# The present token's tap of the q, k, v convolution computed by VectorE from the copied row

### Which function is being tuned?

```python
h = rmsnorm(x, pre_mix_norm_w) * (1.0 + sc_m) + sh_m
proj = h @ w_in
qkv, z, a, b, s_b, s_c, s_h = jnp.split(proj, SPLIT_OFFSETS, axis=-1)
qkv = jax.nn.silu(causal_depthwise_conv(qkv, dn_conv_w))      # width 4
q, k, v = ...                                                 # 4 heads x 128
o = gated_delta_rule_chunked(l2norm(q), l2norm(k), v, g, beta)
o_dn = rmsnorm(o, dn_norm_w) * silu(z)
y_sc = s_b * causal_depthwise_conv(s_c * s_h, sc_conv_w)      # width 3
x = x + g_m * rmsnorm(concat([o_dn, y_sc]) @ w_out)
x = x + g_f * rmsnorm(square(relu(h2 @ w_ff1)) @ w_ff2)
```

### Which lines change?

VectorE now multiplies the present token's tap into `acc` from the row `pre`, as a tensor_scalar ahead of its three other taps, and waits for its end before the first of them. The wait for a free accumulator goes with it from ScalarE to VectorE. ScalarE only copies the bank, and PE's wait for the bank is on that copy.

```diff
@@ -672,7 +672,7 @@
                     return pbanks[n % 2]
                 was, j, at = RING_USER[n - 2]
                 if was == "q":
-                    pe.wait_ge(tap_act, j + 1)
+                    pe.wait_ge(pre_act, j + 1)
                 elif was == "z":
                     pe.wait_ge(zg_dve, j + 1)
                 elif was == "sc":
@@ -1006,10 +1006,6 @@
                         act.wait_ge(ring_pe, ring_done(kind, idx, 0))
                         pre_free(act, "q", idx)
                         act.copy(out=pre[:, 3:3 + GTOK], in_=ps).then_inc(pre_act, 1)
-                        acc_free(act, "q", idx)
-                        if idx == 0:
-                            act.wait_ge(cact_dve, 14)
-                        act.activation(out=acc, in_=ps, func=AF.Identity, scale=cwt[:, c, 3:4]).then_inc(tap_act, 1)
                     elif step == 6:
                         act.wait_ge(conv2, idx + 1)
                         act.activation(out=pre[:, 0:GTOK], in_=acc, func=AF.Tanh).then_inc(tanh_act, 1)
@@ -1219,8 +1215,12 @@
                     if 3 <= step < 6:
                         j = step - 3
                         if j == 0:
-                            dve.wait_ge(tap_act, idx + 1)
                             dve.wait_ge(pre_act, idx + 1)
+                            acc_free(dve, "q", idx)
+                            if idx == 0:
+                                dve.wait_ge(cact_dve, 14)
+                            dve.tensor_scalar(out=acc, in0=pre[:, 3:3 + GTOK], scalar1=cwt[:, c, 3:4], scalar2=None, op0=ALU.mult).then_inc(tap_dve, 1)
+                            dve.wait_ge(tap_dve, idx + 1)
                             dve.wait_ge(pre_head, idx + 1)
                         else:
                             dve.wait_ge((conv0, conv1)[j - 1], idx + 1)
```

More of the change, by code:

```diff
@@ L545, in build_program @@
         pre_act = sem("pre_act")
-        tap_act = sem("tap_act")
+        tap_dve = sem("tap_dve")
         conv0, conv1, conv2 = sem("conv0"), sem("conv1"), sem("conv2")
```

### What did one profiled run look like?

How to read it: one execution, slowest core, us unless ns; L and a number is a source line. 1 busy time by engine, 2 the same in 40 slices (tenths; PEclk the granted TensorE clock), 3 DMA queues, 4 the chain that set the end, 5 groups by cost and what they waited for, 6 DMA issues and landing times.

```text
span 1102.1 us, 21516 instructions; the slowest of 8 cores (1093.9 to 1102.1 us)
## 1 busy us (share of the span) xinstructions
PE 898.4 (82%) x6927; PEld 575.8 (52%) x7024; DVE 588.5 (53%) x1030; ACT 512.1 (46%) x1115; POOL 178.4 (16%) x401
## 2 busy tenths in 40 slices
PE   0265687786787877789878899999999999999996
PEld 0222455554444544445544466666566666666663
DVE  1067488665787777777775332534343434334322
ACT  1366577755776655665666323332323233232311
POOL 5023222311112121222310200100000000000000
PEclk9998799898899999999989999999999999999999
DMA  9999356346001002222950780202020201001000
GB/s 173 183 185 159 53 95 107 49 69 96 21 21 39 2 2 39 40 39 33 157 81 1 128 141 1 78 1 78 1 77 1 74 5 58 21 21 57 1 39 39
DMA packets 45323, 67.89 MB, mean 62 GB/s; under 512 B 4000, under 2 KB 33824, under 8 KB 45216
## 3 DMA queue, kind: packets, MB, share of 16 engines
q0 software_dynamic: 35424, 38.82, 25.2%
q1 hardware_dynamic: 9792, 27.70, 7.7%
HBM read 96.93 MB, written 8.39 MB: 96 GB/s over the span
## 4 chain that ended last, share of the span: by engine, by line
PE 55%; issue 13%; DVE 11%; ACT 11%; DMA 5%; POOL 3%; DVEq 1%; ACTq 0%; POOLq 0%
PE pb L931 17%; PE pb L950 13%; PE pb L772 11%; PE pb L784 4%; DMA arena<-w_ada 3%; DVE arena L1227 2%; POOL arena L1400 2%; DMA arena<-w_out 2%; ACT arena L968 2%; ACT arena L965 1%; PE pb L859 1%; ACT arena L1012 1%; PE pb L868 1%; PE pb L872 1%; DVE arena L1365 1%
## 5 line engine op out<-in xcount | busy, mean ns | idle before, releaser
L772 PE MATMUL pb<-arena 128*128 128x512 bf16 x846 | 232.7, 401 | 40.7 <-ACT arena L1012 23.3
L931 PE MATMUL pb<-arena 128*128 128x256 bf16 x2048 | 228.6, 273 | 1.8 <-DVE arena L1276 1.8
L950 PE MATMUL pb<-arena 128*128 128x512 bf16 x992 | 221.6, 379 | 1.7
L931 PEld LDWEIGHTS pb<-arena 128*128 128x128 bf16 x2048 | 200.3, 98 | 31.8 <-issue 2.2
L1114 ACT ACTIVATE arena<-pb 128x512 f32<-128x512 f32 x128 | 76.4, 597 | 258.1 <-PE pb L931 240.0
L1353 DVE TENSOR_TENSOR arena<-arena 128x512 bf16<-128x512 f32 x128 | 87.6, 691 | 175.5 <-ACT arena L1114 175.5
L950 PEld LDWEIGHTS pb<-arena 128*128 128x128 bf16 x1024 | 99.6, 98 | 110.9
L772 PEld LDWEIGHTS pb<-arena 128*128 128x128 bf16 x896 | 82.3, 102 | 112.3 <-issue 59.3
L1227 DVE SCALAR_TENSOR_TENSOR arena<-arena 128x512 f32<-128x512 f32 x144 | 107.9, 756 | 30.8 <-ACT arena L1012 26.2
L1398 POOL TENSOR_SCALAR arena<-arena 128x1 f32<-128x1 f32 x64 | 14.3, 223 | 502.7 <-ACT arena L965 196.9
L1309 DVE TENSOR_TENSOR arena<-pb,arena 128x512 bf16<-128x512 f32 x96 | 64.9, 684 | 24.2 <-PE pb L859 24.1
(11 more groups left out here) (161 smaller groups left out, 1177.1 us busy)
## 6 DMA issues: line engine op xcount, KB each, us to landing
arena<-x SPq DMA_DIRECT2D x32, 512.0 KB, 4.8
arena<-w_ff POOLq DMA_DIRECT2D x16, 1024.0 KB, 15.3
arena<-w_ada POOLq DMA_DIRECT2D x12, 1024.0 KB, 16.4
out<-arena SPq DMA_DIRECT2D x16, 512.0 KB, 2.6
arena<-w_in POOLq DMA_DIRECT2D x7, 1024.0 KB, 72.7
arena<-w_out POOLq DMA_DIRECT2D x2, 1024.0 KB, 15.0
arena<-b_ada SPq DMA_DIRECT2D x4, 256.0 KB, 8.8
arena<-w_post SPq DMA_DIRECT2D x2, 256.0 KB, 12.6
```

The costliest lines, as they stand in the source:

```text
L772: i = pe.matmul(ps, lhsT=lhsT, rhs=rhs, start=(kc == 0), stop=(kc == 7))
L931: i = pe.matmul(pbanks[n % 2][:, j * 256:(j + 1) * 256], lhsT=w[:, kc, c0:c0 + 128], rhs=yT[:, kc, g * 256:(g + 1) * 256], start=(kc == 0) ...
L950: i = pe.matmul(pbanks[2 + 2 * t + nh], lhsT=hidT[b % 2][:, f, t * 128:(t + 1) * 128], rhs=ff2_s[:, fc, nh * 512:(nh + 1) * 512], start=(f ...
```

### How long did it take before?

| | value |
|---|---|
| median of three runs | 1104.58 us (1103.46 to 1104.78) |
| the profiled execution, its time | 1103.68 us |
| its span on the slowest core | 1102.1 us |
| span of the cores | 1093.9 to 1102.1 us |
| mean granted TensorE clock of the cores, as a share of full speed | 0.960 to 0.967 |
| busy on the slowest core: PE, VectorE, ScalarE, GpSimd | 82%, 53%, 46%, 16% of the span |

### What happened to the run time?

Run time stayed within half a per cent, up by 0.34%.

| | before | after |
|---|---|---|
| median of nine runs | 1104.58 us | 1107.38 us |
| ratio to before, 95% interval | | 1.0034 (1.0021 to 1.0047) |
| profiled execution, span of the slowest core | 1102.1 us | 1105.6 us |
| spans of the cores | 1093.9 to 1102.1 us | 1098.9 to 1105.6 us |
| busy VectorE, ScalarE, GpSimd | 588.5, 512.1, 178.4 us | 609.4, 486.1, 182.8 us |

The kernel became slower by 0.34%, 3.8 us by the ratio (the medians lie 2.8 us apart). Forecast were 5 us less. Ratios go by executions in the chip's fast state alone; one of the nine before was in the slow one (1195.01 us).

A forecast was written before the change was run, and what follows sets the result against it. The prediction took waits passing between engines to bound the mixer part, and PE the feed-forward part. Gains of 9 and 1 us less a 5 us charge gave 5 us less: 1099.5 us, range 1092 to 1108 us.

The forecast's parts named there:

- the tap of ScalarE leaving the path: Mixer part, path that sets the end: the tap has about 1% of the span, 11 us; 9 us of it goes.
- ScalarE's other steps coming earlier: Mixer part, same path: ScalarE's remaining steps there start sooner, perhaps 1 us gained.
- the last term: Mixer part: VectorE's added 19 us stand ahead of convolution and delta rule; a quarter is charged, 5 us lost.
- VectorE's 11% of a chain over the whole span: Path that sets the end: VectorE has 11% of it, against about 1% for the tap.
- no engine is full: Mixer part, 400 to 450 us: PE busy 39.5 of 50 us, VectorE 40.2, ScalarE 29.8; waits between engines set the time.
- The gain of 10 us from the early bank and the relief of ScalarE: Mixer part: 9 us from the tap and 1 us from ScalarE's other steps, before VectorE's charge.
- the 15 us at most: PE's 21 waits for the tap, 35.4 us in all: at most 0.70 us of each goes.
- a share of 1% of the span: ScalarE's tap on the path that sets the end: about 1%, 11 us, of which 9 us were forecast to go.
- VectorE's time for the multiplication: 48 added multiplications in the mixer part: 0.4 us each, 19 us in all, upper bound 34 us.
- The strongest way to the other side: Mixer part: VectorE takes 0.7 us per multiplication, half of 34 us lands on the path, 17 against 10 gained; 1112 us.

### Why was the prediction wrong?

The main cause of the outcome: the 48 multiplications on VectorE cost 14 to 16 us, and what they replaced was worth 12 us. With the multiplication added to the kernel before and nothing else changed, the kernel took 1118.7 us against 1105.0 us, ratio 1.0125, 13.8 us more. With it taken out of the changed kernel, so that the present token has the weight 1, the kernel took 1092.86 us, ratio 0.9893, where the changed kernel has 1.0034: a difference of 15.6 us. The two measure the same cost from both sides. The gain of 11.8 us against the kernel before less the cost of 15.6 us is the 3.8 us that the change lost.

How much of the cost is VectorE's time and how much is the longer chain from the bank to the end of the convolution is shown in part. With the bank given back early and the tap kept on ScalarE, read from the copied row, that chain is as long as in the changed kernel, and the kernel took 1102.77 us, ratio 0.9982. The 5.7 us by which the changed kernel is slower than this one are VectorE's time, if more work on ScalarE brings no gain by itself; the other 9.8 of the 15.6 us can be either, which no run decides.

The sum of the prediction was 9 us from the tap of ScalarE leaving the path, 1 us from ScalarE's other steps coming earlier, less 5 us for VectorE's added work.

- The step that failed is the last term: "VectorE ends waits often enough there that I charge a quarter, 5 us". The measured cost is 14 to 16 us against 23.7 us of busy time, about 60%. No row gave the quarter; beside it stood VectorE's 11% of a chain over the whole span. But the multiplications fall between 64 and 481 us, 38% of the span, and their cost there is uneven (parts of the span cut at the same weight loads of PE, whose order is the same in all these kernels; means of the eight cores). The first fourteen, up to 139 us, where VectorE was busy for 41% of the time before the change, cost under 1 us together. The next four, from 139 to 166 us, where it was busy for 88% (23.8 of 27.1 us), cost 3.5 us: the same piece of PE's work took 30.4 us in the changed kernel and 30.6 us with the multiplication added alone, against 27.1 us before and 26.9 us with it left out. That is 0.9 us each, more than the 0.66 us for which one holds VectorE; of the 3.5 us about 1 us, an estimate, may have come by way of PE's clock. The piece took 26.9 us with the tap on ScalarE and the early bank too, so it isn't the longer chain there. The other thirty, where VectorE was busy for 71 to 77%, cost 10 to 12 us, just under 0.4 us each. The prediction read one stretch, 400 to 450 us with VectorE busy for 40.2 of 50 us, and held that no engine is full; from 150 to 200 us VectorE was busy for 43.2 of 50 us in the same trace.
- The gain of 10 us from the early bank and the relief of ScalarE was of the right size: without the multiplication it came to 11.8 us. Its parts are uneven. The early bank alone brought 2.0 us (0.9972 to 0.9992), though PE's waits for the bank fell by 11 us; the 15 us at most that the prediction worked out from these waits stood outside its sum. The other 9.8 us are what taking the tap off ScalarE brings; ScalarE's time and the shorter way to the convolution were not parted. That 9 us were forecast for this is in part luck: they came from a share of 1% of the span, which the profile gives in whole percents.
- VectorE's time for the multiplication, estimated at 0.4 us and 19 us in all, was 0.49 us and 23.7 us. That is a miss of 5 us of busy time, and at a quarter it would have added 1 us to the charge; it isn't the one that turned the sign. The Trainium skill's page VectorE: DVE Perf Modes, section The perf-mode tier table, lets a tensor_scalar in f32 from SBUF handle two elements in the time of one; the trace agrees as far as 0.48 us against 0.745 us for the two-operand taps of the same shape shows.
- The strongest way to the other side was the right one, the multiplication's cost on the path, and its price of 17 us against 10 us gained was near: 15.6 against 11.8 us. It hung on a wrong condition, 0.7 us for each multiplication with half of it on the path; 0.49 us with about 60% was enough.
- PE's clock went along with the cost. From the clock records, TensorE was at 1.2 GHz instead of 2.4 GHz for 80.8 us before, 83.4 us after, 73.8 us without the multiplication and 100.0 us with it added to the kernel before (means of the eight cores). Over 64 core spans of eight traces, a fit with one constant for each kernel gives 0.25 us of span for each of these us. By this estimate about 5 us of the 13.8 us, and 2.5 us of the 15.6 us, go with the clock, and under 1 us of the changed kernel's loss. The fit doesn't tell cause from effect, since the same waits of PE could make a core later and its clock lower; no run parts the two.
- The wait of the first older tap for the product, which held VectorE 0.66 instead of 0.40 us, looked like the missing cost, and no run shows that it is. With other steps put between the two in either of two ways, the kernel took 1108.19 and 1108.94 us, ratios 1.0031 and 1.0034, as the changed one. In the first of them the wait for the copy grew by 12 us; in the second only half of the idle time was filled, so a cost of a microsecond or two isn't excluded.

### What carries over to other kernels?

Before moving work between engines, look at the receiving engine's busy time stretch by stretch where the work will fall, and not at one stretch or at its share of a chain over the whole span. Here the same multiplication cost next to nothing where VectorE was busy for 41% of the time and more than its own duration where it was busy for 88%. An instruction moved from one engine to another isn't paid for by being shorter: 0.70 us on ScalarE was cheaper than 0.49 us on VectorE. Test such a move by both its halves, the work added alone and the work left out; two runs then give its gain and its cost, where the change itself shows only their difference. Both halves also lengthen or shorten the chain of dependent work, so a third run that keeps the chain and moves only the engine is needed to tell the two apart.

### What did the runs show of the hardware?

- An instruction of VectorE that waits for the one ahead of it begins 0.66 us after the start of a tensor_scalar of 128x512 f32 that itself takes 0.48 us (155.78 to 156.44 us in the changed kernel). One that doesn't wait for it begins 0.40 us after, before the other's recorded end (156.84 to 157.24 us with another block's step put behind the multiplication). The Trainium skill's page VectorE: DVE Perf Modes, section The DRAIN you can't avoid, says of a chain of eight tensor_copy that a semaphore after each one costs nothing extra; here a wait for the result just ahead took 0.26 us of VectorE's time, and the trace decides.
- The same tensor_scalar took 1.84 us on GpSimd in the mean (1.57 us in the median, 3.20 us at most), against 0.49 us on VectorE, while a copy of the same shape took 0.73 us there. The Trainium skill's page GPSIMD Engine Reference, section Elementwise — side-by-side cycle accounting, gives a best case of 769 ns for 512 elements; this form was far from it.
